# Decay exponents of a head pair: bias on ScalarE and one product over re-laid tables

**Profile.** One profiled execution on the slowest core, in us unless ns is written; L12 is line 12 of the kernel. 1 busy time (PEld: TensorE's weight loads), 2 busy tenths in 40 slices (PEclk: granted clock), 3 DMA queues, 4 the chain that ended last, 5 costly groups with the idle time before them and its releaser, 6 DMA issues.

```text
span 952.8 us, 18676 instructions
## 1 busy us (share of the span) xinstructions
PE 855.1 (90%) x8036; PEld 483.1 (51%) x8036; DVE 401.3 (42%) x773; ACT 162.7 (17%) x369; POOL 210.1 (22%) x255
## 2 busy tenths in 40 slices
PE   1899999999899999999999994699998999999940
PEld 1656655555554555564444442455554555555520
DVE  1430012644664589985323265632222322222227
ACT  4121001212222222221010012011111111111113
POOL 0169999600141333330000000100000000000022
PEclk9999999999899999999999997699999999999985
DMA  9942755880310000069200004399999999998427
GB/s 349 419 171 90 274 223 212 290 312 1 133 44 1 1 1 1 0 239 337 115 22 23 9 14 147 142 381 419 390 415 397 352 401 379 406 404 334 152 75 279
DMA packets 41809, 198.91 MB, mean 209 GB/s; under 512 B 6848, under 2 KB 16256, under 8 KB 24704
## 3 DMA queue, kind: packets, MB, share of 16 engines
q1 hardware_dynamic: 22032, 162.82, 43.2%
q0 software_dynamic: 6224, 22.55, 6.8%
q10 hardware_dynamic: 13472, 12.37, 4.1%
HBM read 175.66 MB, written 22.05 MB: 208 GB/s over the span
## 4 chain that ended last, share of the span: by engine, by line
PE 57%; DVE 9%; DMA 3%; issue 2%; POOL 1%; ACT 1%; ACTq 0%; DVEq 0%; POOLq 0%
PE bank L928 19%; PE bank L796 14%; PE bank L941 9%; PE bank L660 6%; DMA slot_out<-yT 2%; PE bank L918 2%; PE bank L933 1%; PE bank L698 1%; DVE ex L1629 1%; DVE xs L1682 1%; DVE xs L2009 1%; POOL ex L1436 1%; DVE ex L1645 1%; PE bank L762 1%; DMA ex<-slot_out,ri 1%
## 5 line engine op out<-in xcount | busy, mean ns | idle before, releaser
L588 PE MATMUL bank<-hT,ring 128*128 128x512 f32 (+1 forms) x640 | 178.4, 438 | 1.5 <-DMA ring<-w_ring 1.5
L588 PEld LDWEIGHTS bank<-hT,ring 128*128 128x128 f32 x640 | 95.8, 192 | 72.0 <-issue 69.8
L1930 DVE TENSOR_TENSOR bcT<-bcT,bank 128x128 f32<-128x128 f32 x51 | 14.6, 287 | 166.4 <-ACT bcT L1255 166.4
L660 PE MATMUL bank<-ring,hT 128*128 128x512 f32 x160 | 76.9, 617 | 4.5 <-DVE ex L1653 2.2
L928 PE MATMUL bank<-ex,yT 128*32 128x256 f32 x1216 | 75.8, 392 | 1.2 <-ACT yT L1265 1.2
L928 PE MATMUL bank<-ring,yT 128*32 128x256 f32 x1248 | 76.5, 387 | 0.0
L796 PE MATMUL bank<-ring,yT 128*128 128x512 f32 x160 | 70.9, 593 | 0.8 <-DVE yT L1691 0.8
L1444 POOL DMA_INDIRECT yT<-h_dram,token_of x16 | 15.5, 969 | 237.2 <-PE bank L918 220.2
L1436 POOL TENSOR_TENSOR ex<-ex,dts 128x512 f32<-128x512 f32 x40 | 44.3, 1106 | 101.6 <-ACT ex L1167 101.5
L928 PEld LDWEIGHTS bank<-ex,yT 128*32 128x32 f32 x1216 | 37.6, 113 | 28.1 <-issue 3.4
L928 PEld LDWEIGHTS bank<-ring,yT 128*32 128x32 f32 x1248 | 38.4, 111 | 26.3 <-issue 2.2
(11 more groups left out here) (311 smaller groups left out, 1228.0 us busy)
## 6 DMA issues: line engine op xcount, KB each, us to landing
ex<-w_exp SPq DMA_DIRECT2D x36, 1024.0 KB, 18.0
ring<-w_exp SPq DMA_DIRECT2D x36, 1024.0 KB, 15.7
ring<-w_ring SPq DMA_DIRECT2D x13, 2048.0 KB, 11.6
yT<-w_late SPq DMA_DIRECT2D x16, 1024.0 KB, 6.6
hT<-w_exp SPq DMA_DIRECT2D x12, 1024.0 KB, 15.8
uT<-w_exp SPq DMA_DIRECT2D x12, 1024.0 KB, 18.2
slot_out<-ex POOLq DMA_DIRECT2D x13, 512.0 KB, 16.7
ex<-x SPq DMA_DIRECT2D x5, 512.0 KB, 8.3
```

What stands on the lines that cost most here:

```text
L588: mm = pe.matmul(o, w[:, k, (f % 4) * P:(f % 4 + 1) * P], hT[:, k, lo:hi], start=(k == 0), stop=(k == KT - 1))
L660: mm = pe.matmul(psb[6][:, :], hT[:, k, j * P:(j + 1) * P], w[:, k, :], start=(k == 0), stop=(k == KT - 1), skip_group_check=True)
L1930: tt(ab[v % 2], sg[v % 2], psb[v % 2][:, P:2 * P], ALU.mult).then_inc(s_ac, 1)
```

**Old kernel.**

| what | value |
|---|---|
| the profiled execution's own time | 954.61 us |
| its span | 952.8 us |
| TensorE busy (matmuls) | 855.1 us, 90% |
| VectorE busy | 401.3 us, 42% |
| GpSimd busy | 210.1 us, 22% |
| ScalarE busy | 162.7 us, 17% |
| mean granted TensorE clock | 0.96 |

**Reference program.**

```python
A_cum = jnp.cumsum(A, axis=-1)
scores = jnp.einsum("bclhn,bcshn->bhcls", Cc, Bc) * jnp.exp(segsum(A))
y_diag = jnp.einsum("bhcls,bcshp->bclhp", scores, xd)
...
y = y_f + y_b                                    # forward and backward scan
y = rmsnorm(y * jax.nn.silu(z), ssd_norm_w)
mix = jnp.concatenate([y, u], axis=-1) @ w_out
```

**Patch.**

- The negated cumulative sums are made once for all pairs, by ten small products of the tables into bank 7 and a copy to `ncum`; they go into the exponential as ScalarE's per-partition bias, so a pair takes four exponentials of 128 columns.
- ScalarE stores the tables to memory (six transfers) and loads them back (one) as `pair_rows`: one partition for each term and pair, 512 columns (two heads, two directions, 128 tokens). One product then makes a pair's positive sums; column `i` of the 0/1 matrix `pairb` selects the pair's three rows.
- z and the transposes of y alternate between banks 6 and 7; the transposes of group `jg` and the copy out of them move to other pairs.
- VectorE adds the two directions first and then multiplies 256 columns by the scores.
- `s_dtr` takes over two other semaphores' counts.

```diff
@@
 
         ada_rows = nc.dram_tensor("ada_rows", [4, 2, D], F32).ap()
         h2_dram = nc.dram_tensor("h2_dram", [TOK, D], F32).ap()
+        decay_rows = nc.dram_tensor("decay_rows", [3, NJ, H, 2, P], BF16).ap()
         slot_out = nc.dram_tensor("slot_out", [SLOTS, D], F32).ap()
 
 
@@
         gT_pw = zf[:, 0:2048].rearrange("p (g k m) -> p g k m", g=4, k=2)
         bcst = uf[:, 2 * D:2 * D + B_ALL]
         tabT = [bf_[0:96, d * 320:(d + 1) * 320].bitcast(BF16) for d in range(2)]
+        pair_rows = dts[0:3 * NJ * HG, 6:8, :].rearrange("p a b -> p (a b)")[:, 0:256].bitcast(BF16)
         yt = [bf_[:, 640:1152], ex[:, 11776:12288]]
 
         wbufs = [ex[:, 8192 + i * 512:8192 + (i + 1) * 512].rearrange("p (h d t) -> p h d t", h=2, d=2)
@@
         def out_bank(j, hf_, c):
 
             return psb[6] if (j, hf_, c) == (0, 0, 1) else psb[2 * c + hf_]
+
+        def z_bank(jg):
+
+            return psb[6 + jg % 2]
+
+        def turn_bank(jg):
+
+            return psb[7] if jg >= 2 * NJ - 3 else psb[6 + jg % 2]
 
         def pooled_banks(i):
 
@@
         s_sout = sem("context_states_stored")
         s_wd = sem("decays_times_dt")
         s_e = sem("exponents_built")
+        s_nc = sem("negated_sums_copied")
+        s_tdw = sem("decay_tables_stored")
+        s_tdr = sem("decay_rows_loaded")
         s_ex = sem("decays_exponentiated")
         s_w = sem("scores_decayed")
         s_dg = sem("diagonal_products")
@@
                 w = ring[:, m % RING, :].rearrange("p (k c) -> p k c", k=KT)
                 if ks[0] == 0 and jg < 2:
                     pe.wait_ge(s_ring[m % RING], 16 * (m // RING + 1))
-                if ks[0] == 0 and jg >= 1:
-                    pe.wait_ge(s_zs, jg)
+                if ks[0] == 0 and jg == 1:
+                    pe.wait_ge(s_nc, 1)
+                if ks[0] == 0 and 2 <= jg < 4:
+                    pe.wait_ge(s_zs, jg - 1)
+                if ks[0] == 0 and jg >= 4:
+                    pe.wait_ge(s_yT, jg - 3)
                 for k in ks:
-                    mm = pe.matmul(psb[6][:, :], hT[:, k, j * P:(j + 1) * P], w[:, k, :],
+                    mm = pe.matmul(z_bank(jg)[:, :], hT[:, k, j * P:(j + 1) * P], w[:, k, :],
                                    start=(k == 0), stop=(k == KT - 1), skip_group_check=True)
                 if ks[-1] == KT - 1:
                     mm.then_inc(s_z, 1)
@@
                     pool_product(n + 2)
             pe.wait_ge(s_st, 5)
             pe.wait_ge(s_u, 8)
+            for d in range(2):
+                for j in range(NJ):
+                    c = j * 32 + d * H
+                    pe.matmul(psb[7][:, c:c + H], tabT[d][:, j * P:(j + 1) * P], nstackb[:, d * H:(d + 1) * H],
+                              start=True, stop=True)
             project_z(0, range(KT))
 
 
@@
                 if i >= 2:
                     pe.wait_ge(s_ex, i - 1)
                 pe.matmul(o[:, :], idb[:, :], MASK4, start=True, stop=False, skip_group_check=True)
-                o4 = o[:, :].rearrange("p (h d t) -> p h d t", h=2, d=2)
-                for d in range(2):
-                    c = d * H + hh
-                    pe.matmul(o4[:, :, d, :], tabT[d][:, j * P:(j + 1) * P],
-                              nstackb[:, c:c + 2].unsqueeze(2).to_broadcast([96, 2, P]), start=False, stop=False,
-                              skip_group_check=True)
-                for q in range(4):
-                    h, d = hh + q // 2, q % 2
-                    c = d * H + h
-                    mm = pe.matmul(o[:, q * P:(q + 1) * P], stackb[:, c:c + 1].to_broadcast([96, P]),
-                                   tabT[d][:, j * P:(j + 1) * P], start=False, stop=True,
-                                   skip_group_check=True)
-                mm.then_inc(s_e, 1)
+                if i == 0:
+                    pe.wait_ge(s_tdr, 16)
+                pe.matmul(o[:, :], pairb[:, i:i + 1].to_broadcast([3 * NJ * HG, P]), pair_rows, start=False, stop=True,
+                          skip_group_check=True).then_inc(s_e, 1)
 
             def diagonal(i):
                 j, hh = i // HG, 2 * (i % HG)
@@
 
             def turn_y(jg):
                 pe.wait_ge(s_yc, jg + 1)
-                if jg >= 1:
+                pe.wait_ge(s_zs, min(jg + 3, 2 * NJ))
+                if jg >= 2 * NJ - 2:
                     pe.wait_ge(s_yT, jg)
                 for q in range(4):
                     k = 4 * (jg % 2) + q
-                    mm = pe.transpose(psb[7][:, q * P:(q + 1) * P], xs[:, jg // 2, k * P:(k + 1) * P], ident)
+                    mm = pe.transpose(turn_bank(jg)[:, q * P:(q + 1) * P], xs[:, jg // 2, k * P:(k + 1) * P], ident)
                 mm.then_inc(s_ytr, 1)
 
 
@@
                 if NS - 3 <= i < NS + 1:
 
                     if i == NS - 3:
-                        pe.wait_ge(s_zs, 2 * NJ)
+                        pe.wait_ge(s_zs, 2 * NJ - 1)
+                        pe.wait_ge(s_yT, 2 * NJ - 3)
                     project_part(0, 0, 1, range(2 * (i - NS + 3), 2 * (i - NS + 4)))
                 if i >= 3:
                     k = i - 3
                     diagonal(k)
                     if k % 4 == 0 and k // 4 >= 2:
                         from_states(k // 4)
-                    if k % 4 == 1 and k // 4 >= 1:
+                    if k % 4 == 3 and k // 4 >= 1:
                         turn_y(k // 4 - 1)
 
             pe.wait_ge(s_yp, 2 * NJ)
@@
                     act.wait_ge(s_so, 2 * (d + 1))
                     act.dma_start(s_out[d].rearrange("(i p) n -> p i n", p=P),
                                   sout[d].rearrange("p (i n) -> p i n", n=N)).then_inc(s_sout, 16)
+            def store_tables():
+
+                act.wait_ge(s_tabs, 2)
+                for c in range(3):
+                    for d in range(2):
+                        r = c * 32 + d * H
+                        act.dma_start(decay_rows[c].rearrange("j h d t -> h j d t")[:, :, d, :],
+                                      tabT[d][r:r + H, :].rearrange("p (j t) -> p j t", j=NJ)).then_inc(s_tdw, 16)
+
+            store_tables()
             for i in range(4, 8):
+                if i == 6:
+                    act.wait_ge(s_tdw, 96)
+                    act.dma_start(pair_rows, decay_rows.rearrange("c j (q h) d t -> (c j q) (h d t)", h=2)).then_inc(
+                        s_tdr, 16)
                 scale_pooled(i)
 
             def tanh_z(jg):
                 act.wait_ge(s_z, jg + 1)
                 if jg >= 3:
                     act.wait_ge(s_yc, jg - 2)
-                act.activation(zbuf[jg % 3], psb[6][:, :], ACT.Tanh, scale=0.5).then_inc(s_zt, 1)
+                act.activation(zbuf[jg % 3], z_bank(jg)[:, :], ACT.Tanh, scale=0.5).then_inc(s_zt, 1)
 
             def exps(i):
                 j, hh = i // HG, 2 * (i % HG)
                 act.wait_ge(s_e, i + 1)
                 if i >= WBUFS:
                     act.wait_ge(s_dg, i - WBUFS + 1)
-                act.activation(wbuf(i)[:, :, :, :], psb[4 + i % 2][:, :].rearrange("p (h d t) -> p h d t", h=2, d=2),
-                               ACT.Exp).then_inc(s_ex, 1)
+                for q in range(4):
+                    c = j * 32 + (q % 2) * H + hh + q // 2
+                    ins = act.activation(wbuf(i)[:, q // 2, q % 2, :], psb[4 + i % 2][:, q * P:(q + 1) * P], ACT.Exp,
+                                         bias=ncum[:, c:c + 1])
+                ins.then_inc(s_ex, 1)
 
             def square_y(jg):
                 act.wait_ge(s_yc, jg + 1)
@@
                 act.activation(junk_y, xs[:, jg // 2, (jg % 2) * 512:(jg % 2 + 1) * 512], ACT.Square,
                                accum_out=stat[:, 16 + jg:17 + jg]).then_inc(s_ys, 1)
 
+            act.wait_ge(s_z, 1)
+            act.activation(ncum, psb[7][:, 0:160], ACT.Copy).then_inc(s_nc, 1)
+            act.wait_ge(s_nc, 1)
             tanh_z(0)
             for i in range(NJ * HG):
                 if i % 4 == 3 and i // 4 + 1 < 2 * NJ:
@@
             pool.tensor_copy(maskb[:, :, :], bcst[:, B_MASK:B_MASK + 256].rearrange("p (a b) -> p a b", a=2))
             pool.tensor_copy(strictb[:, :], bcst[:, B_STRICT:B_STRICT + P])
             pool.tensor_copy(onesb[:, :], ones)
-            pool.tensor_copy(stackb[:, :], bcst[0:96, B_STACK:B_STACK + 32])
+            pool.tensor_copy(pairb, bcst[0:3 * NJ * HG, B_PAIR:B_PAIR + NJ * HG])
             pool.tensor_scalar(nstackb[:, :], bcst[0:96, B_STACK:B_STACK + 32], -1.0, None,
                                ALU.mult).then_inc(s_cast, 1)
 
@@
                 if i == 0:
                     dve.wait_ge(s_gs, 3)
                 w = wbuf(i)
-                step(tt(w.rearrange("p h d t -> p (h d) t"), w.rearrange("p h d t -> p (h d) t"),
-                        gT[:, j, hh // HG, :].unsqueeze(1).to_broadcast([P, 4, P]), ALU.mult))
-
-                tt(w[:, :, 0, :], w[:, :, 0, :], w[:, :, 1, :], ALU.add).then_inc(s_w, 1)
```

(26 more changed lines are left out.)

**Estimate beforehand.** TensorE was taken to set the pace in the stage from 291 to 438 us. Savings of 8.8 + 1.5 - 1.1 - 1 = 8.2 us gave 945.5 us, with 941.5 to 950.5 us in 8 of 10 cases.

**Outcome.** The kernel now needs 1.6% less time.

The changed kernel takes 939.17 us (median of 4 runs, 938.50 to 939.72) against 954.72 us before (median of 4): 15.55 us less. The ratio is 0.9836, 95% interval 0.9819 to 0.9853.

A forecast was written before the change was run, and what follows sets the result against it.

The forecast's parts named there:

- I count 1.5 us: z products: a second bank for z removes 1.5 us of their 4.5 us idle, 2.2 us of it behind the silu.
- A pair saves 8.8 us: TensorE's products for a head pair: about 0.22 us saved for each of 40 pairs, 8.8 us in all.
- The merging of four into one saves almost nothing by itself: Pair's positive products on TensorE: four together cost 0.22 us, one of 512 columns 0.21 us; the bias brings the saving.
- All of it on the path, since TensorE ran gapless: Pair products: the whole 8.8 us saved on TensorE shortens the time, as TensorE ran gapless through them.
- Ten small products, at most 1.1 us: Ahead of z on TensorE: ten new 16-column products, 0.11 us each, add at most 1.1 us to the path.
- The tables' way through memory: Ahead of the stage: storing and loading the tables fits, with ScalarE idle 7.25 us before 278.66 and first exponents at 298.14.
- ScalarE, 1.5 us a pair at most: ScalarE's exponentials: four of 0.37 us replace one of 597 ns, 36 us more in all, with ScalarE a fifth busy.
- VectorE limits the gain by 1 us: Middle of the stage: VectorE, 0.8 to 0.9 busy, with y's copy two pairs later, takes 1 us off the gain.
- The way to the other side: Later turn and copy tie VectorE and TensorE: ten groups lose 1.3 us each, ending at 958 us; slower had chance 0.04.

**Why the prediction was wrong.**

The direction and the place were right, and so was TensorE's saving of 0.22 us in a pair's products. The size was not: 8.2 us were forecast, 15.6 us came, and the time fell below the range.

**Main cause.** In the kernel before, z had one PSUM bank, and the steady groups of four pairs were tied to a chain that left TensorE: exponential, GpSimd's product with dt, VectorE's scores, end of a group's outputs, silu of z, and back to the next z products. The chain of waits of the kernel before shows one round (start us, us, what):

```profile
389.15 0.60 ACT ex L1167
...
389.82 1.06 POOL ex L1436
...
390.90 0.70 DVE ex L1645
...
391.97 0.69 DVE bcT L1680
...
392.69 1.56 DVE xs L1682
...
394.27 0.70 DVE btok L1653
...
395.01 2.84 PE bank L660 x6
```

The last step on VectorE is the silu (L1653); the z products (L660) write the bank that it reads. Taking products out of the pairs alone did nothing: with the bias alone the kernel took 954.93 us against 955.22, with the wait ahead of z grown from 0.20 to 0.97 us a group. Taking the second bank alone did little: 952.68 against 954.44 us, and with VectorE's new order beside it 951.59 against 955.22. All of the change but the second bank and the places that came with it gave 949.52 us, all of it 939.17. So the main cause is the pair of them: the second bank cuts that chain, and only then does TensorE's saving in the pairs set the time. In every run the bank came together with the later places of the transposes, and no run separates the two. The Trainium skill ("PSUM — Partial Sum Buffer", "Summary: rules for kernel authors") has the rule that goes with it: to read PSUM while matmuls run, aim the matmuls at a different bank. This case shows what that is worth as a wait: the idle time of the z products fell from 4.5 to 0.1 us.

**The step that failed: the second bank, "I count 1.5 us".** From the first pair to the last group's z products the stage lost 16.19 us (110.82 before, 94.63 after). The 33 pairs in it are 33 times 0.28 us (0.22 in their products, 0.06 behind them), 9.24 us; the other 6.95 us are put down to the waits ahead of z. The run with the second bank alone agrees: the same distance fell by 7.32 us there. The forecast had read the idle column of the z products as 2.2 us behind the silu. That was one buffer's part; with the silu's other buffer it is 3.9 of the 4.5 us. The column is also short in three ways. A wait of 0.20 us in it cost some 0.41 us a group: the z products started 0.36 us later behind the products ahead of them than they do without a wait, and took 0.05 us longer. The wait of 1.98 us was followed by a slower clock, 1.70 us, which stands in no idle column. And the waits were a floor, not a sum to be subtracted from: they grew when the pairs became cheaper.

**A pair saves 8.8 us: short by 2.4.** The columns were right, 0.22 us a pair. In addition the first product behind a pair takes 0.59 us in place of 0.65, 40 times 0.06 = 2.4 us. This is the one thing that the single product brings over four: with four products put back into the changed kernel a group takes 12.63 us in place of 12.39. "The merging of four into one saves almost nothing by itself" thus left out these 2.4 us.

**All of it on the path, since TensorE ran gapless: failed too.** This held only with the second bank, as the run with the bias alone shows. Gapless products next to one wait per group do not show that an engine sets the pace; the wait per group does, however small.

**Ten small products, at most 1.1 us: the bound held,** but the sum took off all of it, and they delayed z by 0.26 us (290.68 to 290.94 in the trace after). **The tables' way through memory: held;** the load landed 17 us ahead of its use. **ScalarE, 1.5 us a pair at most: held,** four exponentials took 1.14 us together.

**VectorE limits the gain by 1 us: right, but elsewhere and larger.** Within the groups it is no limit: in the trace after it waits there for TensorE's transposes, 10.6 us between 330 and 392.5 us. At the end of the stage TensorE waits 2.31 us for VectorE in place of 0.78, and in this execution the clock falls behind that wait: 1.53 and 1.70, together 3.2 us given back. With VectorE's old order put back into the changed kernel the stage was 4.0 us longer in its trace, and the median 1.8 us higher.

In sum, by the traces' stage: 11.2 for 40 pairs, 6.95 for the waits ahead of z, less 3.2 at the end, gives 14.9 us; measured 14.91. As the 6.95 is a remainder, this sum has to close. The 11.2 has a measurement of its own: with the second bank and VectorE's new order but without the cheaper pair, the stage took 144.83 us against 133.62.

**The way to the other side,** that the later transposes and copies tie VectorE and TensorE together and each group loses 1.3 us, did not occur: every steady group became 1.53 us shorter. Its sum was also off: ten times 1.3 us is more than the 8.2 us gained, so its 958 us would have been a loss of 4 us and not a stage that gains nothing.

**What to carry to other kernels.**

A small wait that comes back in every round may be the visible end of a chain through other engines; such a chain is a floor, and a saving on the busiest engine then mostly lengthens the wait. Give the handover a second buffer and make the work cheaper in one step, for each alone can look worthless (here 0 us for the bias and 1.8 us, not clear of the noise, for the bank; the whole change, with a cheaper step on VectorE, 15.6). When idle time is priced, look at the granted clock in the stretch behind it, too.

**What the runs showed of the hardware that was not expected.**

- The granted clock fell behind idle times of TensorE of about 2 us: to 0.62 on average behind 1.98 us before, to 0.64 behind 2.31 us in the changed kernel, to 0.50 behind 2.40 us with two banks alone; each time 16 or fewer products took 1.7 to 2.7 us longer. Behind 2.26 us in the changed kernel with four products it did not fall, nor behind 2.04 us in the one with VectorE's old order, so the length of the idle time alone doesn't tell. The Trainium skill ("TensorE: Matmul & The Clock Gate", "What's actually happening") says that a gate sets the array's clock by how busy it has been, at half or full rate; the traces agree in that each of these falls stands behind an idle stretch.
- Four 128-column products were as fast as one of 512, 0.22 us, but the first f32 product behind them took 0.65 us in place of 0.59. The trace before has the next weights loading only with the last of the four; after, they load from the start of the single product.
- VectorE's last step of a group's outputs took 1.55 us (median) before, while GpSimd worked on a pair, and 0.69 us after, where the two no longer met. It was part of the chain of the kernel before. No run isolates this.
